# Four slots for the attention output before its transpose, and weight loads issued in quarters

### What is the reference?

```python
def swa_mixer(h, w_in, w_out, sinks):
    proj = jnp.einsum('btd,de->bte', h, w_in)
    q, k, v, z = jnp.split(proj, [...], axis=-1)
    ...
    def block(args):                      # 128 queries, 256 keys
        n, qn, kn, vn = args
        s = jnp.einsum('bqhgd,bkhd->bhgqk', qn, kn).astype(jnp.float32) * SW_SCALE + bias
        ...
        p = jnp.exp(s - m)
        denom = jnp.sum(p, axis=-1, keepdims=True) + jnp.exp(sink - m)
        pr = (p / denom).astype(vn.dtype)
        return jnp.einsum('bhgqk,bkhd->bqhgd', pr, vn)
    ...
    out = out.astype(h.dtype) * jax.nn.silu(z)
    return jnp.einsum('bte,ed->btd', out, w_out)

def reference(...):
    for layer in range(DEPTH):
        mod = jnp.einsum('bd,de->be', c_act, ada_w[layer]) + ada_b[layer]
        shift, scale, gate = jnp.split(mod[:, None, :], 3, axis=-1)
        h = x * (1.0 + scale) + shift
        y = hgrn2_mixer(...) if layer % 2 == 0 else swa_mixer(...)
        x = layer_norm(DEEPNORM_ALPHA * x + (1.0 + gate) * y, ln_g[layer], ln_b[layer])
    return x
```

### Which lines change?

Two more slots are given to `otm`. They lie in `smask`, the mask tile of the first layer's scan, which nothing reads in the second layer. The product of step V now waits for the transpose of step V-4. The transposes are issued as before. Each of the ten weight loads issued within the attention steps is cut into four of a quarter of the size, one issued in each of four successive steps; the semaphore thresholds of their readers follow. The first piece goes out in the same step as the whole load did, or up to four steps later.

```diff
-        otm = [bf16v(93 + i, 512) for i in range(2)]
+        otm = [bf16v(93, 512), bf16v(94, 512), smask[:, 0:256].bitcast(BF16), smask[:, 256:512].bitcast(BF16)]
...
-        def pool_wo1(j):
-            pool.dma_start(out=wo1[j], in_=swwo_d[j].rearrange("p (c n) -> p c n", n=1024)).then_inc(ld_wo1[j], 16)
+        def pool_wo1(j, k):
+            pool.dma_start(out=wo1[j][:, k, :], in_=swwo_d[j][:, k * 1024:(k + 1) * 1024]).then_inc(ld_wo1[j], 16)
...
+        def pool_w_sw4(view, s, n, k):
+            pool.dma_start(out=view[:, 2 * k:2 * k + 2, :],
+                           in_=swwi_d[n][:, k * 1024:(k + 1) * 1024].rearrange("p (c n) -> p c n", n=512)).then_inc(s, 16)
...
         def pool_mixer1():
             for V in range(64):
                 pool_w(V)
-                if V == 1:
-                    pool.wait_ge(c_ps, 32)
-                    pool_w_sw(wq1[1], ld_q1[1], 1)
-                if V == 2:
-                    pool_w_sw(wz1[1], ld_z1[1], 6)
-                if V == 5:
-                    pool.wait_ge(kv_ps, 16)
-                    pool_wo1(0)
+                if 1 <= V <= 4:
+                    if V == 1:
+                        pool.wait_ge(c_ps, 32)
+                    pool_w_sw4(wq1[1], ld_q1[1], 1, V - 1)
+                if 5 <= V <= 8:
+                    pool_w_sw4(wz1[1], ld_z1[1], 6, V - 5)
+                if 9 <= V <= 12:
+                    if V == 9:
+                        pool.wait_ge(kv_ps, 16)
+                    pool_wo1(0, V - 9)
...
         def sp_oT1(V):
...
-            sp.dma_start(out=oT[:, o * 4:o * 4 + 4, qb * 128:(qb + 1) * 128], in_=otm[V % 2],
+            sp.dma_start(out=oT[:, o * 4:o * 4 + 4, qb * 128:(qb + 1) * 128], in_=otm[V % 4],
                          transpose=True).then_inc(oT1_in[V % 4], 16)
...
-                        pe.wait_ge(ld_wo1[e // 4], 16)
+                        pe.wait_ge(ld_wo1[e // 4], 64)
...
-                pe.wait_ge(ld_q1[o % 2], 16 * (o // 2 + 1))
+                pe.wait_ge(ld_q1[o % 2], (16, 64, 80, 128)[o])
...
-                pe.wait_ge(ld_z1[o % 2], 16 * (o // 2 + 1))
+                pe.wait_ge(ld_z1[o % 2], (16, 64, 80, 128)[o])
...
         def dve_o(V):
-            if V >= 2:
-                dve.wait_ge(oT1_in[(V - 2) % 4], 16 * ((V - 2) // 4 + 1))
-            dve.tensor_tensor(otm[V % 2].rearrange("p (a i d) -> p a i d", i=4, d=64), nv[:, :, :, 0:64],
+            if V >= 4:
+                dve.wait_ge(oT1_in[V % 4], 16 * (V // 4))
+            dve.tensor_tensor(otm[V % 4].rearrange("p (a i d) -> p a i d", i=4, d=64), nv[:, :, :, 0:64],
```

More of the change, by code:

```diff
@@ L395, in pool_mixer1 @@
-                if V == 48:
-                    pool.wait_ge(z1_ps, 48)
-                    pool_wo1(2)
+                if 1 <= V <= 4:
[8 more added lines that the diff above has]
+                    pool_wo1(0, V - 9)
@@ new lines, in pool_mixer1 @@
+                if 13 <= V <= 16:
+                    if V == 13:
+                        pool.wait_ge(q1_ps, q_no(0, 3, 3) + 1)
+                    pool_w_sw4(wq1[0], ld_q1[0], 2, V - 13)
+                if 17 <= V <= 20:
+                    if V == 17:
+                        pool.wait_ge(z1_ps, 16)
+                    pool_w_sw4(wz1[0], ld_z1[0], 7, V - 17)
+                if 21 <= V <= 24:
+                    pool_wo1(3, V - 21)
+                if 28 <= V <= 31:
+                    if V == 28:
+                        pool.wait_ge(q1_ps, q_no(1, 3, 3) + 1)
+                    pool_w_sw4(wq1[1], ld_q1[1], 3, V - 28)
@@ new lines, in pool_mixer1 @@
+                if 33 <= V <= 36:
+                    if V == 33:
+                        pool.wait_ge(z1_ps, 32)
+                    pool_w_sw4(wz1[1], ld_z1[1], 8, V - 33)
+                if 45 <= V <= 48:
+                    if V == 45:
+                        pool.wait_ge(q1_ps, q_no(2, 3, 3) + 1)
+                    pool_wo1(1, V - 45)
+                if 49 <= V <= 52:
+                    if V == 49:
+                        pool.wait_ge(z1_ps, 48)
+                    pool_wo1(2, V - 49)
```

### Where does the old version spend its time?

How to read it: one execution, slowest core, us unless ns; L and a number is a source line. 1 busy time by engine, 2 the same in 40 slices (tenths; PEclk the granted TensorE clock), 3 DMA queues, 4 the chain that set the end, 5 groups by cost and what they waited for, 6 DMA issues and landing times.

```text
span 1250.5 us, 28127 instructions; the slowest of 8 cores (1234.7 to 1250.5 us)
## 1 busy us (share of the span) xinstructions
PE 1126.3 (90%) x8808; PEld 629.2 (50%) x8808; DVE 791.4 (63%) x1424; ACT 731.6 (59%) x1235; POOL 665.7 (53%) x524
## 2 busy tenths in 40 slices
PE   0479999999999999999779998996999999979995
PEld 0236656666666666656535544643444444434442
DVE  0247777777778777778737546344566666666775
ACT  1466767777776777777524545374676666651222
POOL 2035776787776677787747656111222222224887
PEclk9999999999999999999979999998999999999998
DMA  9934444433331222232283772037452614332443
GB/s 158 258 96 61 69 69 69 69 60 55 45 51 32 36 35 36 35 53 35 35 169 85 165 189 101 35 49 84 63 83 46 98 31 67 74 74 88 154 162 118
DMA packets 56416, 102.99 MB, mean 82 GB/s; under 512 B 38096, under 2 KB 38352, under 8 KB 52560
## 3 DMA queue, kind: packets, MB, share of 16 engines
q0 software_dynamic: 10368, 55.71, 26.5%
q1 hardware_dynamic: 45904, 45.48, 14.7%
HBM read 123.33 MB, written 16.78 MB: 112 GB/s over the span
## 4 chain that ended last, share of the span: by engine, by line
PE 58%; DMA 12%; POOL 12%; issue 7%; DVE 6%; ACT 5%; DVEq 0%; POOLq 0%; ACTq 0%; SPq 0%
PE pair L742 11%; PE pair L549 8%; PE bank L769 8%; PE bank L812 8%; POOL sb_arena L215 5%; PE pair L538 4%; DMA sb_oT<-xT 3%; DMA sb_arena<-x 3%; PE pair L560 3%; PE pair L575 3%; POOL sb_arena L225 2%; PE pair L828 2%; PE pair L841 2%; DMA sb_oT<-sb_arena 2%; DMA sb_oT<-ada_w 2%
## 5 line engine op out<-in xcount | busy, mean ns | idle before, releaser
L742 PE MATMUL pair<-sb_arena,sb_oT 128*128 128x512 bf16 x1024 | 229.5, 386 | 1.9 <-DMA sb_arena<-hg_w_out 1.9
L365 POOL TENSOR_TENSOR sb_arena<-sb_arena,sb_den 128x512 f32<-128x512 f32 x64 | 66.6, 1040 | 263.7 <-DVE sb_den L1351 263.7
L742 PEld LDWEIGHTS pair<-sb_arena,sb_oT 128*128 128x128 bf16 x1024 | 101.6, 99 | 124.2 <-issue 10.3
L1079 ACT ACTIVATE sb_arena<-pair 128x1024 bf16<-128x1024 f32 x124 | 120.4, 1021 | 23.7 <-PE pair L828 23.6
L350 POOL TENSOR_TENSOR sb_arena<-sb_arena 128x1024 f32<-128x1024 f32 x32 | 86.0, 2688 | 89.2 <-ACT sb_arena L1046 89.2
L538 PE MATMUL pair<-sb_hT,sb_arena 128*128 128x512 bf16 x512 | 122.6, 383 | 8.7 <-ACT sb_hT L899 8.7
L1329 DVE TENSOR_TENSOR sb_arena<-sb_arena 128x1024 bf16<-128x1024 bf16 x124 | 90.7, 731 | 62.5 <-ACT sb_arena L1079 62.5
L560 PE MATMUL pair<-sb_hT,sb_arena 128*128 128x512 bf16 x512 | 124.1, 386 | 3.1 <-DVE sb_arena L1171 3.1
L812 PE MATMUL bank<-sb_arena,sb_hT 128*128 128x512 bf16 x512 | 122.1, 381 | 2.1 <-DVE sb_arena L1372 2.1
L575 PE MATMUL pair<-sb_arena,sb_hT 128*128 128x128 bf16 x2048 | 122.9, 220 | 1.1 <-DMA sb_arena<-hg_w_qv 1.1
L549 PE MATMUL pair<-sb_hT,sb_arena 128*128 128x512 bf16 x512 | 121.9, 381 | 2.1 <-ACT sb_arena L909 2.1
(11 more groups left out here) (115 smaller groups left out, 2009.6 us busy)
## 6 DMA issues: line engine op xcount, KB each, us to landing
out<-sb_arena SPq DMA_DIRECT2D x32, 512.0 KB, 2.9
sb_oT<-ada_w POOLq DMA_DIRECT2D x12, 1024.0 KB, 15.7
sb_arena<-sw_w_in POOLq DMA_DIRECT2D x9, 1024.0 KB, 13.9
sb_arena<-hg_w_fz POOLq DMA_DIRECT2D x16, 512.0 KB, 9.1
sb_arena<-hg_w_qv POOLq DMA_DIRECT2D x16, 512.0 KB, 6.9
sb_arena<-x SPq DMA_DIRECT2D x16, 512.0 KB, 9.3
sb_arena<-out SPq DMA_DIRECT2D x16, 512.0 KB, 4.2
sb_oT<-xT POOLq DMA_DIRECT2D x3, 2048.0 KB, 43.2
```

The source lines that it names most:

```text
L742: mm = pe.matmul(banks[(tt % 2) * 2 + nb], oT[:, e, tt * 128:(tt + 1) * 128], w[:, nb * 512:(nb + 1) * 512], start=(e == 0), stop=(e == 15))
L1079: act.activation(P[V % 2][:, b * 1024:(b + 1) * 1024], (pair01 if b == 0 else pair23)[:, :], AF.Exp, scale=0.125).then_inc(p_exp, 1)
```

### How fast was the old version?

| | before |
|---|---|
| time, median of 3 | 1254.9 us (1246.01 to 1255.16) |
| the profiled execution's own time | 1251.55 us |
| its span, slowest core (core 1) | 1250.5 us |
| spans of the eight cores | 1234.7 to 1250.5 us |
| TensorE busy | 1126.3 us (90%) |
| VectorE / ScalarE / GpSimd busy | 791.4 / 731.6 / 665.7 us |
| granted TensorE clock, core 1 | 0.980 of full |
| attention steps, core 1 | about 816 to 1125 us of the span |

### What was expected?

TensorE was taken to bound the attention stage; removing 10.6 us idle and 0.6 us slow clock gives 11.2 us, with perhaps half a microsecond elsewhere. The forecast was 1254.9 - 12 = 1243 us, within 1236 to 1250.

### Faster or slower?

The kernel now needs 1.1% less time.

| | before | after |
|---|---|---|
| median of five runs each, in us | 1254.9 | 1239.69 |
| undisturbed runs of those, in us | 1246.01 to 1255.16 | 1238.51 to 1239.69 |
| ratio after / before | | 0.9894, 95% interval 0.9851 to 0.9937 |
| profiled execution | 1251.55 | 1239.00 |
| its span, core 1 | 1250.5 | 1238.0 |

The ratio is worth 13.3 us of the 1254.9. A "product" is VectorE's last operation of a step, which writes `otm` (L1337 before, L1349 after).

The account below looks back on a forecast made before the run.

Parts of the forecast that it names:

- TensorE bounds the stage and one gap breaks it: Attention stage: TensorE's matmuls run back to back at about 4.6 us a step, except at a transpose of 19.97 us.
- the transpose stood behind the bytes of the two loads: In the attention stage's gap, transposes queued behind two 1 MB weight loads, of 15.6 us each by the median.
- the change acts twice: On the gap: four slots hide transposes up to about 18 us, and quarters make the transpose far shorter than 20 us.
- The idle TensorE time: TensorE's idle time in the attention stage's gap, some 10.6 us of the 20 us from 835, is removed.
- shorter waits elsewhere: Shorter waits for transposes outside the gap may give half a microsecond.
- The slower clock behind the gap: First gate projection after the gap took 2.43 us against 1.83; removing this saves 0.6 us.
- The strongest way to a slower end: Forty small issues delay GpSimd's division, VectorE's product and TensorE by 0.5 us each: 1263 or 1268 us; slower chance 0.03.
- Within 1%: Outcome for the whole kernel's time, within 1% of the time before; chance 0.51.
- faster by over 1%: Outcome for the whole kernel's time, below 1242.4 us; chance 0.46.

### Why was the prediction right?

The prediction was 1243 us, 12 us less than before, with a range of 1236 to 1250. The median was 1239.69 us, and the ratio of 0.9894 (0.9851 to 0.9937) is worth 13.3 us.

**The main cause.** Before the change, the first two weight loads of the attention stage, 1 MB each, were issued 4.7 us apart, and a transpose of VectorE's product issued between them took up to 20.0 us to land. Two slots cover only 8.4 us of that, so VectorE stood for 11.5 us on the slowest core and TensorE for 10.6 us. Moving nothing but the second and third load three and four steps later, with whole loads and two slots, gave a ratio of 0.9893 (0.9846 to 0.994), the whole of the gain. Quarters of loads spread over the steps, with two slots, gave 0.9885 (0.9849 to 0.9921); the same quarters issued four at a time gave 0.995 (0.9927 to 0.9972). The four slots alone gave 0.9967 (0.9928 to 1.0006). So the gain is the spreading of the loads in time, which the quarters bring with them.

**That TensorE bounds the stage and one gap breaks it** was right. TensorE's waits for VectorE's product fell from 18.0 to 7.1 us on core 1, and the 7.1 that are left lie in the last steps, where the engines hand on in turn. The stage became 13.0 us shorter (296.2 to 283.2).

**That the transpose stood behind the bytes of the two loads** was right for most of its 20 us. In the first 12 us after its issue the loads had 87.3% of the DMA engines' time and the transposes 2.7%. In the last 4 us the loads were all but over and the transposes' own packets ran slowly, which is unexplained. With four slots and a third load put close behind the two the worst landing was 32.2 us. The packets' size is a part of it: with the same bytes bunched in 2 KB packets in place of 8 KB the worst landing was 12.8 us. The Trainium skill, "DMA: Bandwidth & Descriptors", section "Queues, rings and completion order", says that each DMA engine goes round its queues and drains a whole packet of one before it switches. If the transposes' waits for the loads' packets were all of the landing, a quarter of the packet size would make it about a quarter; the trace agrees in the direction alone, as 12.8 is far from a quarter of 20.0.

**That the change acts twice** was the step that failed. The prediction let the slots act beside the quarters, by hiding any transpose of up to about 18 us. The bound is right: wherever a product waited with four slots, the wait was the landing less 17.6 us. But once the quarters are spread, the worst landing is 6.4 us against the 8.4 us that two slots cover, and the slots have nothing to hide. Alone they do not hold either: the transposes do not stay under 18 us. The longest landing of a core ran from 10.6 to 29.6 us in two traced executions, and the 29.6 left a wait of 12.0 us on one core of eight; that execution took 1250.74 us. Since the time is that of the slowest core, one such core is enough. That landing had a third load in the queue, which the steps that ran on had let out before the second had landed, and four transposes under way at once; which of the two lengthened it is open.

**The sum.** The idle TensorE time was put at 10.6 us, with half a microsecond for shorter waits elsewhere; TensorE's waits for the product fell by 10.9, so elsewhere it was 0.3. The slower clock behind the gap was put at 0.6 us, from the first gate projection alone (2.43 against 1.83 us). The chain of the kernel before shows it also in the two groups of matmuls ahead of that projection:

```profile
854.95 1.04 PE pair L841 x16
855.99 0.97 PE pair L828 x3
```

They take 0.49 and 0.54 us in a regular step. The granted clock was 0.50 of full from 855 to 857 us, the lower of its two levels (1.2 GHz), 0.76 in the mean of 857 to 859.4 us, and full (2.4 GHz) from there on. Over the three groups that is 1.6 us, so this term was mis-sized by 1.0. About 0.2 us of it is the restart and not the clock, as the first group behind a shorter wait took 0.65 us at full clock. 10.9 + 1.6 = 12.5 of the stage's 13.0 us; the other 0.5 is not traced to a row.

**The strongest way to a slower end**, small issues that hold up GpSimd's division, did not come about. An issue costs GpSimd 0.59 us, for a quarter as for a whole load, and in the steps with one it still stood idle for 3.0 us ahead of its division. VectorE waited for GpSimd five times, for 6.8 us in sum, against three times for 4.1 before. Three of the five waits, of 1.4 us each, lie in the middle of the stage, where TensorE did not wait for the product at all.

**The likelier of two outcomes.** "Within 1%" had been given a chance of 0.51 and "faster by over 1%" 0.46; the kernel came out 1.1% faster, with an interval from 0.6% to 1.5%, so the measurement does not tell the two apart.

### What carries over to other kernels?

Where small transfers that compute waits for share the DMA engines with prefetches, look at when the prefetches are issued before giving the waiter more buffers: moving two loads by three or four steps, with no new buffer and no new instruction, gave here the whole 1.1%. More slots cover a fixed time (here 8.4 us with two, 17.6 us with four), and by keeping the steps going they let the next prefetch, and more of the small transfers, into queues that are still full. Size a prefetch by what stands behind it as well as by its own rate: the Trainium skill, "DMA: Bandwidth & Descriptors", section "Rules for kernel authors", wants at least 1 MiB per transfer for the highest bandwidth, and here, where the two queues took 44% of the DMA engines' time over the stage, 256 KB apiece cost nothing that the time shows, and two of 1 MB together cost 11.5 us of waiting.

### What did the runs show of the hardware?

A transpose of 128x512 bfloat16 from SBUF to SBUF lands in 2.4 us when it is alone, in up to 10.0 us beside one load of 1 MB, in up to 20.0 beside two, and in up to 32.2 us where a third load follows in the next step (15.5 to 32.2 over the eight cores). A load of 1 MB (as bfloat16) took 8.5 us by the median with no other behind it and 15.6 us with another on the slowest core, but 9.7 us on the core whose longest transpose was 11.4 us: two loads in a row do not crowd every core.

The sync engine, too, is held when transposes pile up: the issue of one took 1.2 us as a rule, and up to 9.5 us with four slots and whole loads (up to 12.4 us with the third load in the next step).

Which core is hit differs from run to run: the same kernel with four slots and whole loads had a worst landing of 10.6 us on one core and 29.6 us on another within one execution, and its runs spread from 1239.67 to 1253.32 us, where the kernels with spread loads kept within 1.8 us. What decides between the cores was not tried; that the cores load the same weights from HBM at the same time is a guess.

The short gap seen here cost as much behind it as the long one. The eight matmuls of the gate projection, 1.83 us at full clock, took 3.36 us behind a wait of 3.3 us (granted clock 0.50 from 852 to 855 us, the level of 1.2 GHz) and 2.43 us behind one of 10.6 us, where part of the slow time fell on the smaller groups ahead of them. Summed over the groups that took longer than in a regular step the loss was 1.9 us behind the short gap and 1.6 us behind the long one.
